# Row-wise expert weights, permuted normed rows and reordered first loads in a two-layer decoder trunk

## The chip, the cores and the metric

The kernel runs on one core of one Trainium2 chip. The metric is the device time of one execution in microseconds (us), as the median of several runs. A profile of one further execution gives the times of single instructions, counted from the start of its span. TensorE (PE) multiplies matrices, VectorE (DVE), ScalarE (ACT) and GpSimd (POOL) work on tiles, SyncE (SP) only issues DMAs; ScalarE and GpSimd issue DMAs as well, and all DMAs share 16 DMA engines. TensorE's granted clock has two levels, 1.2 and 2.4 GHz; the profile gives it as a share of the higher one.

## The reference, cut to what matters

512 tokens of 1024 features go through two layers. Layer 0 mixes with a convolution module beside stick-breaking attention, layer 1 with a gated MLP. Each layer then has cross-attention into 256 memory tokens, and a mixture of 16 experts (the best of 4 groups, the two best of its 4 experts). All in float32.

```python
def hier_moe(xn, wg, bg, we, be, w_gate, w_up, w_down):
    t = xn.reshape(bsz * s_len, d)
    lg = t @ wg + bg                                  # 4 groups: softmax, top 1
    le = (t @ we + be).reshape(n_tok, 4, 4)           # 4 experts a group: softmax, top 2
    ...                                               # gates (n_tok, 16), two of them not zero
    h = silu(einsum('td,edf->tef', t, w_gate)) * einsum('td,edf->tef', t, w_up)
    y = einsum('tef,efd->td', h * gates[:, :, None], w_down)

def reference(x, mem, ...):
    memn = rmsnorm(mem, mem_norm_g)
    h = x
    for i in range(2):
        xn = rmsnorm(h, norm_mix[i])
        h = h + (mixer_ab(xn, ...) if i == 0 else mixer_c(xn, ...))
        h = h + cross_attn(rmsnorm(h, norm_xa[i]), memn, ...)
        h = h + hier_moe(rmsnorm(h, norm_ffn[i]), ...)   # w_gate, w_up: (16, 1024, 256); w_down: (16, 256, 1024)
    return rmsnorm(h, final_norm_g)
```

## The kernel before, in words

**Tiles and precision.** Tokens are held as four tiles of 128 rows (`h`, [128, 4, 1024]). A product in float32 is made of three passes on rounded operands: each operand is split in a high part and the rest (`hi`, `lo`), and hi·hi, lo·hi and hi·lo are added up in PSUM. Weights come in granules of 1 MB ([128, 2048]): a ring of six slots (`raw`) is filled by SP, ScalarE copies a granule to its high part (`hi_part`, L1135), VectorE subtracts that to get the low part in place (`lo_part`, L1510), and TensorE multiplies (`granule`, L648). A slot is filled again when the granule six places earlier has been used (`w_used`).

**Order.** The order on each engine is written out by hand; engines wait for each other by semaphores. TensorE is given fill matmuls (`keep_clock(n)`, L625) where it would idle, so many at each place.

**Head.** SP issues the four loads of `x` (L406) and waits until the gain vectors and convolution taps are in (`vecs_loaded`, issued by ScalarE at L1124 and L1125), and then issues the weights. ScalarE issues the load of the memory tokens behind the taps; GpSimd issues eight narrow router loads (L502 to L508). TensorE does 16 fills, transposes the vectors and, in four pieces, the taps; VectorE copies both out of PSUM (`vecs_ready`, L1584), takes the square sums of tiles 2 and 3 (ScalarE those of 0 and 1), forms the factors with ScalarE's Sqrt (`roots`, L1158), and scales the rows (`norm_tiles`, L1558). After 14 fills TensorE transposes them (L663). ScalarE and VectorE split them to `a_hi` (L1172) and `a_lo` (L1568), both behind the first two weight granules in their order (`prep(2)`), and after 7 more fills the first granule runs.

**Router and experts.** `experts(l)` transposes `h`, multiplies it by the router weights, and works out on VectorE (`router`) which rows go to which expert, in a long run of small operations; TensorE in the meantime does other matmuls (layer 0) or fills (layer 1). Beside it VectorE scales the rows (`xn_tile`), GpSimd multiplies them by the norm gain into `xg` (L540) and stores them to DRAM (`xn_dram`, L543). SP holds a few expert loads until these multiplies are done (`xn_gained`), since they go into the same memory. Then, one block of 128 rows for each expert, GpSimd gathers rows from `xn_dram` by index (`xs`, L551), TensorE transposes them (L964), ScalarE and VectorE split them, TensorE multiplies by gate and up (`gate_up`, L976, 24 matmuls of 512 columns), VectorE forms the hidden product (L1922), TensorE transposes it (L983) and multiplies by the down weights (`down`, L999, 12 matmuls), and ScalarE stores the block to DRAM. GpSimd makes half of the down granule's low part (L566), and issues the gather two blocks ahead between those.

**Layout of the expert weights.** Row `k * 128 + p` of an expert's gate and up weights lies on partition `p`, so a granule takes 4 rows of 256 numbers for each partition, 1 KB runs, gate and up side by side in each row's 512 columns:

```python
rows = slice(part * GC * P, (part + 1) * GC * P)
return [pick(w)[:, rows, :].rearrange("o (k p) n -> p (o k) n", p=P) for w in (ex_w_gate, ex_w_up)]
...
eng.dma_start(d4[:, :, 0:FE], views[0]).then_inc(done, 16)
eng.dma_start(d4[:, :, FE:2 * FE], views[1]).then_inc(done, 16)
```

`load_expert` is called by SP for the stream, and by GpSimd for an overflow path that runs only when an expert has more than 128 rows.

Of the kernel before, what the change touches and what calls it, by code (L numbers as in the profile page):

```python
# [21 lines left out]
def trunk_program(nc, x, mem, mem_norm_g, norm_mix, norm_xa, norm_ffn, final_norm_g,  # L22
# [7 lines left out]
    P = 128  # L30
    _, T, D = x.shape
# [71 lines left out]
    family("xn", [(f"xn_{tag}", n) for tag, n in NORMS if tag not in LATE])  # L103
# [87 lines left out]
    xg = at("xg", [P, 2, D], fp32, 164 * K)  # L191
# [82 lines left out]
    tap_in = at("tap_in", [P, CH], fp32, 189 * K)  # L274
# [80 lines left out]
    def expert_views(l, e, part):  # L355

        pick = (lambda w: w[l, bass.ds(e, 1)]) if not isinstance(e, int) else (lambda w: w[l, e:e + 1])
        if part < 2:
            rows = slice(part * GC * P, (part + 1) * GC * P)
            return [pick(w)[:, rows, :].rearrange("o (k p) n -> p (o k) n", p=P) for w in (ex_w_gate, ex_w_up)]  # L360
        return [pick(ex_w_down).rearrange("o (k p) n -> p (o k) n", p=P)]

    def load_expert(eng, l, e, part, dst, done):
        views = expert_views(l, e, part)
        if part < 2:
            d4 = dst.rearrange("p (k n) -> p k n", k=GC)
            eng.dma_start(d4[:, :, 0:FE], views[0]).then_inc(done, 16)
            eng.dma_start(d4[:, :, FE:2 * FE], views[1]).then_inc(done, 16)
        else:
            eng.dma_start(dst.rearrange("p (k n) -> p k n", k=2), views[0]).then_inc(done, 16)  # L370
# [33 lines left out]
    def _(sp):  # L404
        for i in range(TT):
            sp.dma_start(h[:, i, :], x[0, i * P:(i + 1) * P, :]).then_inc(sem(f"x_loaded{i}"), 16)  # L406
        sp.wait_ge(*have("vecs_loaded", 16 * 8))
# [12 lines left out]
        def load_experts(l):  # L420
# [11 lines left out]
            sp.wait_ge(*have(f"xn_gained{l}", 2))  # L432
# [3 lines left out]
            sp.wait_ge(*have(f"xn_gained{l}", TT))  # L436
# [14 lines left out]
        for n in range(first["moe0"]):  # L451
            load(n)
        load_experts(0)
# [15 lines left out]
    def _(pool):  # L469
# [21 lines left out]
        for t, pattern, base, ch in ((iota4, [[1, NG]], 0, 0), (iota_b, [[1, NB]], 0, 0),  # L491
# [7 lines left out]
                       allow_small_or_imprecise_dtypes=True).then_inc(sem("router_consts"), 1)  # L499
        with nc.allow_non_contiguous_dma(reason="router weights are narrow"):  # L500
# [9 lines left out]

        pool.wait_ge(*have("vecs_ready", 2))
        nc.gpsimd.memset(conv_in[:, :, 0:PAD], 0.0).then_inc(sem("conv_padded"), 1)
# [11 lines left out]
        def moe(l):  # L524
# [10 lines left out]
            pool.wait_ge(*have(f"gain_loaded{l}", 16))  # L535
            for i in range(TT):
                pool.wait_ge(*have(f"xn_ffn{l}", i + 1))
                if i >= 2:
                    pool.wait_ge(*have(f"xn_stored{l}_{i % 2}", 16))
                nc.gpsimd.tensor_tensor(xg[:, i % 2, :], xn_tile(i), gain_b[:], ALU.mult  # L540
                                        ).then_inc(sem(f"xn_gained{l}"), 1)
                pool.wait_ge(*have(f"xn_gained{l}", i + 1))
                pool.dma_start(xn_dram[l][i * P:(i + 1) * P, :], xg[:, i % 2, :]  # L543
                               ).then_inc(sem(f"xn_stored{l}_{i % 2}"), 16)
# [74 lines left out]
    def _(pe):  # L619
# [68 lines left out]
        keep_clock(16)  # L688
        pe.wait_ge(*have("vecs_loaded", 16 * 8))
        nc.tensor.transpose(ps[:, 0, 0:NV], vec_in[0:NV, :], ident[0:NV, 0:NV]).then_inc(sem("vecs_in_psum"), 1)  # L690
        for m in range(CC):
            last = nc.tensor.transpose(ps[:, 1, m * TAPS:(m + 1) * TAPS], tap_in[0:TAPS, m * P:(m + 1) * P],
                                       ident[0:TAPS, 0:TAPS])
        last.then_inc(sem("vecs_in_psum"), 1)
# [3 lines left out]
        keep_clock(14)  # L698
        transposes("mix0")
        pe.wait_ge(*have("split_lo_mix0", 1))  # L700
        keep_clock(7, 0)
# [194 lines left out]
        def experts(l):  # L896
# [71 lines left out]
            def gate_up(e, part, granule_at):  # L968
# [3 lines left out]
                w = w_hi[:, hs, :], lo_at(slot)  # L972
                for kk in range(GC):
                    k = GC * part + kk
                    for c, (x_part, w_part) in enumerate(((xs_hi, w[0]), (xs_lo, w[0]), (xs_hi, w[1]))):
                        last = mm(ps[:, 2 + e, :], x_part[:, e, k, :], w_part[:, kk * BANK:(kk + 1) * BANK],  # L976
# [72 lines left out]
            with pe.If(n_over > 0):  # L1049

                with pe.Fori(0, OVERFLOW) as j:
# [7 lines left out]
                    for k in range(KD):  # L1059
                        last = mm(ps[:, 2, :], xs_full[:, k, :], over_w[k // GC][:, (k % GC) * BANK:(k % GC + 1) * BANK],  # L1060
                                  start=(k == 0), stop=(k == KD - 1))
# [1030 lines left out]
```

## Time and profile before

| | |
|---|---|
| time, median of 3 runs | 1253.22 us (1252.59 to 1255.63) |
| profiled execution | 1260.89 us, its span 1259.3 us |
| TensorE busy | 1138.2 us, 90% |
| VectorE busy | 781.9 us, 62% |
| ScalarE busy | 549.0 us, 44% |
| GpSimd busy | 219.4 us, 17% |
| mean granted clock of TensorE | 0.963 |
| DMA | 210.22 MB in 122764 packets, 73113 of them under 2 KB |
| `w_lo` on VectorE, L1510 | 144 operations, 2267 ns each |
| chain that ended last | TensorE 66%, DMA 12%, VectorE 9%, ScalarE 5%, issue 4%, GpSimd 3% |

Busy shares are averages over stages with different limits. Matmuls are pipelined, so that each lasts longer than the step from one to the next. The chain is followed back from the last instruction to what released it, step by step; "issue" is time in which the profile shows no cause. Idle time is put down to the releaser that came last.

### The profile page before, as it was taken

Reading aid. Unit: us, or ns where it says so; the run is one execution under the profiler, and the core shown is the slowest. Engines: PE = TensorE matmul, PEld = TensorE weight load, DVE = VectorE, ACT = ScalarE, POOL = GpSimd, SP = SyncE. Lnnn points to the kernel's source line nnn. Section 1 sums busy time; section 2 is a strip of 40 time slices with the busy share of each in tenths; the row PEclk is TensorE's granted clock in tenths of the full one; section 3 lists DMA queues with packets and bytes.
Section 4 is the critical chain, followed back from the end, with each engine's and each line's share of the span. In section 5 each row is a group of like instructions: output and inputs, shape, how many; then the busy total and the mean of one; then the engine's idle time right before and its main releaser. Section 6 shows DMA issues by size and latency. Waiting matters only on the chain.

```text
span 1259.3 us, 13960 instructions
## 1 busy us (share of the span) xinstructions
PE 1138.2 (90%) x5394; PEld 914.8 (73%) x5394; DVE 781.9 (62%) x878; ACT 549.0 (44%) x585; POOL 219.4 (17%) x145
## 2 busy tenths in 40 slices
PE   6999998988999999999899899999999989998880
PEld 5888885656787689777777678878776877776760
DVE  4359995572543436688798663653633276878765
ACT  4212345443323424377677443231323224777652
POOL 3000000000000003143344400030000042444433
PEclk8999998998999999999899999989999999999895
DMA  9232251000211126689999473322222355999625
GB/s 313 80 101 100 101 181 53 1 1 33 101 67 67 61 74 212 213 298 371 349 367 369 168 256 101 100 68 86 98 68 104 131 175 188 361 359 362 248 85 206
DMA packets 122764, 210.22 MB, mean 167 GB/s; under 512 B 7445, under 2 KB 73113, under 8 KB 122712
## 3 DMA queue, kind: packets, MB, share of 16 engines
q1 hardware_dynamic: 108064, 165.69, 38.5%
q0 software_dynamic: 9600, 25.89, 6.0%
q10 hardware_dynamic: 5048, 17.93, 3.6%
q8 instruction: 36, 0.59, 0.2%
q14 instruction: 16, 0.13, 0.0%
HBM read 194.79 MB, written 23.07 MB: 173 GB/s over the span
## 4 chain that ended last, share of the span: by engine, by line
PE 66%; DMA 12%; DVE 9%; ACT 5%; issue 4%; POOL 3%; ACTq 0%; DVEq 0%; POOLq 0%; SPq 0%
PE ps L648 42%; PE ps L976 6%; DMA xs<-xn_dram,tok_i 5%; DMA raw<-in_ex_w_down 4%; PE ps L999 3%; DVE w_lo L1510 3%; PE ps L869 2%; ACT w_hi L1135 2%; POOL w_lo L566 2%; PE ps L848 2%; PE ps L964 2%; DMA y_back<-ys_dram,slot_i 1%; PE ps L625 1%; PE ps L790 1%; PE ps L918 1%
## 5 line engine op out<-in xcount | busy, mean ns | idle before, releaser
L1510 DVE TENSOR_TENSOR w_lo<-raw,w_hi 128x2048 fp32r<-128x2048 f32 x144 | 325.5, 2267 | 116.9 <-ACT w_hi L1135 116.4
L1135 ACT ACTIVATE w_hi<-raw 128x2048 fp32r<-128x2048 f32 x144 | 275.3, 1917 | 206.0 <-PE ps L648 180.1
L648 PE MATMUL ps<-w_hi,a_hi 128*128 128x512 f32 x352 | 140.3, 399 | 7.4 <-DVE a_lo L1573 2.9
L648 PE MATMUL ps<-w_hi,a_lo 128*128 128x512 f32 x352 | 138.6, 394 | 0.0
L648 PE MATMUL ps<-w_lo,a_hi 128*128 128x512 f32 x352 | 138.4, 393 | 0.0
L648 PE MATMUL ps<-a_hi,w_hi 128*128 128x512 f32 x320 | 126.8, 396 | 4.3 <-DVE a_lo L1568 4.3
L648 PE MATMUL ps<-a_lo,w_hi 128*128 128x512 f32 x320 | 125.6, 392 | 0.0
L648 PE MATMUL ps<-a_hi,w_lo 128*128 128x512 f32 x320 | 125.4, 392 | 0.0
L566 POOL TENSOR_TENSOR w_lo<-raw,w_hi 128x1024 fp32r<-128x1024 f32 x27 | 82.5, 3057 | 179.3 <-ACT w_hi L1135 179.3
L976 PE MATMUL ps<-w_hi,xs_hi 128*128 128x512 f32 x256 | 104.9, 410 | 2.2 <-DVE w_lo L1510 1.1
L976 PE MATMUL ps<-w_hi,xs_lo 128*128 128x512 f32 x256 | 101.3, 396 | 0.0
L976 PE MATMUL ps<-w_lo,xs_hi 128*128 128x512 f32 x236 | 93.7, 397 | 0.0
L1578 DVE TENSOR_TENSOR h<-ps,h 128x512 f32<-128x512 f32 x32 | 21.0, 688 | 108.9 <-PE ps L648 108.9
L648 PEld LDWEIGHTS ps<-w_hi,a_hi 128*128 128x128 f32 x352 | 67.1, 191 | 22.4 <-issue 3.6
L1620 DVE SCALAR_TENSOR_TENSOR conv_acc<-conv_in,constants,conv_acc 128x512 f32<-128x512 f32 x120 | 80.8, 751 | 0.0
L648 PEld LDWEIGHTS ps<-w_hi,a_lo 128*128 128x128 f32 x352 | 67.2, 191 | 14.2 <-issue 0.5
L648 PEld LDWEIGHTS ps<-w_lo,a_hi 128*128 128x128 f32 x352 | 67.1, 191 | 14.2
L648 PEld LDWEIGHTS ps<-a_hi,w_hi 128*128 128x128 f32 x320 | 60.9, 190 | 17.7 <-DVE a_lo L1568 4.7
L529 POOL DMA_DIRECT2D mem_tok<-in_mem x1 | 0.7, 712 | 411.0 <-PE ps L869 411.0
L625 PE MATMUL ps<-before,ones_r 128*128 128x512 f32 x215 | 60.7, 440 | 11.3 <-DVE ones_r L1582 4.5
L648 PEld LDWEIGHTS ps<-a_lo,w_hi 128*128 128x128 f32 x320 | 60.8, 190 | 13.1 <-issue 0.5
L648 PEld LDWEIGHTS ps<-a_hi,w_lo 128*128 128x128 f32 x320 | 60.7, 190 | 12.9
(316 smaller groups left out, 2026.2 us busy)
## 6 DMA issues: line engine op xcount, KB each, us to landing
raw<-in_ex_w_gate SPq DMA_DIRECT2D x59, 512.0 KB, 7.5
raw<-in_ex_w_up SPq DMA_DIRECT2D x59, 512.0 KB, 10.3
raw<-in_ex_w_down SPq DMA_DIRECT2D x27, 1024.0 KB, 11.2
ys_dram<-y_sb ACTq DMA_DIRECT2D x32, 512.0 KB, 6.9
raw<-in_ab_w_in SPq DMA_DIRECT2D x10, 1024.0 KB, 7.7
raw<-in_xa_wk SPq DMA_DIRECT2D x8, 1024.0 KB, 5.0
raw<-in_xa_wv SPq DMA_DIRECT2D x8, 1024.0 KB, 5.1
raw<-in_xa_wq SPq DMA_DIRECT2D x8, 1024.0 KB, 5.0
```

Source lines behind the costliest of these rows:

```text
L566: nc.gpsimd.tensor_tensor(lo_at(ring_pos[n])[:, half], raw_at(ring_pos[n])[:, half], w_hi[:, n % SPLIT, half].bitcast(fp32), ALU.subtract) ...
L625: mm(ps[:, bank, :].rearrange("p (a n) -> p a n", n=P), ones_r[:], before[:].unsqueeze(1).to_broadcast([P, BANK // P, P]), start=True, sto ...
L648: last = mm(o, lhs, rhs, start=(k == 0 and c == 0), stop=(k == KD - 1 and c == 2))
L848: last = mm(ps[:, b, (i % 2) * M:(i % 2 + 1) * M], xq[:, 2 * hd + c, i * P:(i + 1) * P], kx[:, 2 * hd + c, :], start=(c == 0), stop=(c == 1))
L869: last = mm(ps[:, 6 + c2, :], vx[:, c, f0:f0 + P], xpt[:, hd % 2, c, :], start=(c == 0), stop=(c == MT - 1))
L964: last = nc.tensor.transpose(ps[:, k // 4, (k % 4) * P:(k % 4 + 1) * P], xs[:, s, k * P:(k + 1) * P], ident[:])
L976: last = mm(ps[:, 2 + e, :], x_part[:, e, k, :], w_part[:, kk * BANK:(kk + 1) * BANK], start=(k == 0 and c == 0), stop=(k == KD - 1 and c ...
L999: last = mm(ps[:, 5 + half, :], h_part[:, e, c, :], w_part[:, cut], start=(c == 0 and m == 0), stop=(c == 1 and m == 2))
L1135: A(w_hi[:, hs, :], raw_at(slot), ACT.Copy).then_inc(sem("w_hi_ready"), 1)
L1510: V.tensor_tensor(lo_at(slot)[:, 0:end], raw_at(slot)[:, 0:end], w_hi[:, hs, 0:end].bitcast(fp32), ALU.subtract).then_inc(sem("w_lo_ready" ...
L1578: V.tensor_tensor(h[:, i, cut], ps[:, 4 * s + i, :], h[:, i, cut], ALU.add).then_inc(sem(name), 1)
L1620: V.scalar_tensor_tensor(out=conv_acc[:, m, :], in0=conv_in[:, m, j:j + T], scalar=taps[:, m, j:j + 1], in1=conv_acc[:, m, :], op0=ALU.mul ...
```

## The change

**First loads.** SP no longer waits for the vectors. ScalarE issues the taps as 124 rows of 128 numbers in two loads, and no longer the memory tokens; SP issues those behind the third weight granule. Vectors and taps are transposed in one piece each into another PSUM bank, and ScalarE copies them out, between its square sums and its Sqrt. GpSimd issues the router loads after the second granule is used, and VectorE scales the router weights after most of the convolution. The fills are 14, 10 and 6 in place of 16, 14 and 7.

**Normed rows.** VectorE multiplies by factor and gain in one operation and writes column `8 p + k` of a row to place `k * 128 + p`; GpSimd only stores. SP's waits are for the stores.

**Expert weights.** Row `p * 8 + k` of gate and up lies on partition `p`, and row `p * 2 + k` of down, so that a partition's rows are contiguous in DRAM (4 and 8 KB). Gate and up fill one half of a granule each, and a matmul reads its 512 moving columns from both. The hidden product is written to places that fit the down rows.

```diff
-    family("xn", [(f"xn_{tag}", n) for tag, n in NORMS if tag not in LATE])
+    family("xn", [(f"xn_{tag}", n) for tag, n in NORMS if tag not in LATE and tag[:3] != "ffn"])
...
         if part < 2:
-            rows = slice(part * GC * P, (part + 1) * GC * P)
-            return [pick(w)[:, rows, :].rearrange("o (k p) n -> p (o k) n", p=P) for w in (ex_w_gate, ex_w_up)]
-        return [pick(ex_w_down).rearrange("o (k p) n -> p (o k) n", p=P)]
+            ks = slice(part * GC, (part + 1) * GC)
+            return [pick(w).rearrange("o (p k) n -> p (o k) n", p=P)[:, ks, :] for w in (ex_w_gate, ex_w_up)]
+        return [pick(ex_w_down).rearrange("o (p k) n -> p (o k) n", p=P)]
+    def gate_up_columns(w):
+        return w.rearrange("p (h k n) -> p k h n", h=2, k=GC)
+    def by_row_of_expert(tile, per):
+        return tile.rearrange("t (k p) -> t p k", k=per)
...
-            d4 = dst.rearrange("p (k n) -> p k n", k=GC)
-            eng.dma_start(d4[:, :, 0:FE], views[0]).then_inc(done, 16)
-            eng.dma_start(d4[:, :, FE:2 * FE], views[1]).then_inc(done, 16)
+            for half, view in enumerate(views):
+                eng.dma_start(dst[:, half * GC * FE:(half + 1) * GC * FE].rearrange("p (k n) -> p k n", k=GC), view
+                              ).then_inc(done, 16)
...
     def _(sp):
-        sp.wait_ge(*have("vecs_loaded", 16 * 8))
...
-            sp.wait_ge(*have(f"xn_gained{l}", 2))
+            sp.wait_ge(*have(f"xn_stored{l}_0", 16 * (TT // 2)))
             load(m + x0)
...
-            sp.wait_ge(*have(f"xn_gained{l}", TT))
+            sp.wait_ge(*have(f"xn_stored{l}_1", 16 * (TT // 2)))
...
         for n in range(first["moe0"]):
             load(n)
+            if n == 2:
+                sp.dma_start(mem_tok[:], mem[0].rearrange("(i p) d -> p i d", p=P)).then_inc(sem("mem_loaded0"), 16)
...
+        pool.wait_ge(*have("vecs_ready", 2))
+        nc.gpsimd.memset(conv_in[:, :, 0:PAD], 0.0).then_inc(sem("conv_padded"), 1)
+        pool.wait_ge(*have("w_used", 2))
         with nc.allow_non_contiguous_dma(reason="router weights are narrow"):
...
-            pool.wait_ge(*have(f"gain_loaded{l}", 16))
             for i in range(TT):
-                pool.wait_ge(*have(f"xn_ffn{l}", i + 1))
-                if i >= 2:
-                    pool.wait_ge(*have(f"xn_stored{l}_{i % 2}", 16))
-                nc.gpsimd.tensor_tensor(xg[:, i % 2, :], xn_tile(i), gain_b[:], ALU.mult
-                                        ).then_inc(sem(f"xn_gained{l}"), 1)
                 pool.wait_ge(*have(f"xn_gained{l}", i + 1))
-                pool.dma_start(xn_dram[l][i * P:(i + 1) * P, :], xg[:, i % 2, :]
-                               ).then_inc(sem(f"xn_stored{l}_{i % 2}"), 16)
+                pool.dma_start(xn_dram[l][i * P:(i + 1) * P, :], xn_tile(i)
+                               ).then_inc(sem(f"xn_stored{l}_{i // 2}"), 16)
...
-        keep_clock(16)
-        pe.wait_ge(*have("vecs_loaded", 16 * 8))
-        nc.tensor.transpose(ps[:, 0, 0:NV], vec_in[0:NV, :], ident[0:NV, 0:NV]).then_inc(sem("vecs_in_psum"), 1)
-        for m in range(CC):
-            last = nc.tensor.transpose(ps[:, 1, m * TAPS:(m + 1) * TAPS], tap_in[0:TAPS, m * P:(m + 1) * P],
-                                       ident[0:TAPS, 0:TAPS])
-        last.then_inc(sem("vecs_in_psum"), 1)
+        keep_clock(14)
+        pe.wait_ge(*have("vecs_loaded", 16 * 9))
+        nc.tensor.transpose(ps[:, 7, 0:NV], vec_in[0:NV, :], ident[0:NV, 0:NV])
+        nc.tensor.transpose(ps[:, 7, P:P + TAPS * CC], tap_in[0:TAPS * CC, :], ident[0:TAPS * CC, 0:TAPS * CC]
+                            ).then_inc(sem("vecs_in_psum"), 1)
         pe.wait_ge(*have("vecs_ready", 2))
-        keep_clock(14)
+        keep_clock(10)
         transposes("mix0")
         pe.wait_ge(*have("split_lo_mix0", 1))
-        keep_clock(7, 0)
+        keep_clock(6, 0)
...
-                w = w_hi[:, hs, :], lo_at(slot)
+                w = gate_up_columns(w_hi[:, hs, :]), gate_up_columns(lo_at(slot))
+                o = ps[:, 2 + e, :].rearrange("p (h n) -> p h n", h=2)
...
-                        last = mm(ps[:, 2 + e, :], x_part[:, e, k, :], w_part[:, kk * BANK:(kk + 1) * BANK],
+                        last = mm(o, x_part[:, e, k, :], w_part[:, kk],
...
-        act.dma_start(tap_in[0:TAPS, :], ab_conv_w[0]).then_inc(sem("vecs_loaded"), 16)
-        act.dma_start(mem_tok[:], mem[0].rearrange("(i p) d -> p i d", p=P)).then_inc(sem("mem_loaded0"), 16)
+        tap_rows = ab_conv_w[0].rearrange("t (c p) -> (t c) p", p=P)
+        for r0, r1 in ((0, 112), (112, TAPS * CC)):
+            act.dma_start(tap_in[r0:r1, :], tap_rows[r0:r1, :]).then_inc(sem("vecs_loaded"), 16)
...
+            if tag == "mix0":
+                act.wait_ge(*have("vecs_in_psum", 1))
+                copy_out("vecs_ready", vecs[:], ps[:, 7, 0:NV])
+                copy_out("vecs_ready", taps[:].rearrange("p c t -> p t c"),
+                         ps[:, 7, P:P + TAPS * CC].rearrange("p (t c) -> p t c", c=CC))
             if tag not in LATE and tag[:3] != "ffn":
                 roots(tag)
...
+                if tag[:3] == "ffn":
+                    V.scalar_tensor_tensor(out=by_row_of_expert(xn_tile(i), KD),
+                                           in0=src(i).rearrange("t (p k) -> t p k", k=KD), scalar=n_y[:, i:i + 1],
+                                           in1=gain_b[:].rearrange("t (p k) -> t p k", k=KD), op0=ALU.mult,
+                                           op1=ALU.mult).then_inc(sem(f"xn_gained{tag[3:]}"), 1)
+                    continue
...
-        dve.wait_ge(*have("vecs_in_psum", 2))
-        V.tensor_copy(vecs[:], ps[:, 0, 0:NV]).then_inc(sem("vecs_ready"), 1)
-        V.tensor_copy(taps[:].rearrange("p c t -> p (c t)"), ps[:, 1, 0:CC * TAPS]).then_inc(sem("vecs_ready"), 1)
         norm("mix0")
         norm_tiles("mix0")
         prep(2)
+        dve.wait_ge(*have("vecs_ready", 2))
         split("mix0", "split_hi_mix0", "split_lo_mix0")
...
-                V.tensor_tensor(hid[:, e, :], ps[:, 2 + e, FE:2 * FE], silu_g[:, e, :], ALU.mult
+                V.tensor_tensor(by_row_of_expert(hid[:, e, :], 2),
+                                ps[:, 2 + e, FE:2 * FE].rearrange("t (p k) -> t p k", k=2),
+                                silu_g[:, e, :].rearrange("t (p k) -> t p k", k=2), ALU.mult
```

The overflow path has the same changes of layout. The scaling of the router weights moves as a whole from ahead of the convolution to behind `conv(3)`.

## Rows read from the trace of the kernel before

**Rows 1.** chain that ended last, three pieces; start us, us, what.

```profile
4.23 8.83 DMA tap_in<-in_ab_conv_w
...
31.25 99.05 PE ps L648 x432
...
523.39 4.56 DMA xs<-xn_dram,tok_i
```

**Rows 2.** timeline, 0 to 31 us; start, us, engine, line, tile.

```profile
1.10 1.81 SPq L406 DMA_DIRECT2D h<-in_x  x4
...
4.48 6.31 PE L625 MATMUL ps<-before,ones_r 128*128 128x512 f32 x16 [4.48 <-DVE ones_r L1582]
...
8.68 1.28 ACT L1158 ACT_TABLE_LOAD   x1
...
14.55 5.93 PE L625 MATMUL ps<-before,ones_r 128*128 128x512 f32 x14 [0.52 <-DVE constants L1585]
...
17.14 0.20 ACT L1158 ACTIVATE constants<-constants 128x4 f32<-128x4 f32 x1 [7.17 <-DVE constants L1536]
...
19.07 1.92 ACT L1135 ACTIVATE w_hi<-raw 128x2048 fp32r<-128x2048 f32 x1 [1.72 <-DMA raw<-in_ab_w_in]
19.51 1.41 DVE L1558 TENSOR_SCALAR xn_more<-h,constants 128x1024 f32<-128x1024 f32 x2
...
20.32 1.91 PE L663 MATMUL ps<-constants,xn 128*128 128x128 f32 x16
...
24.89 2.29 DVE L1510 TENSOR_TENSOR w_lo<-raw,w_hi 128x2048 fp32r<-128x2048 f32 x1 [1.58 <-ACT w_hi L1135]
27.10 5.35 DVE L1568 SCALAR_TENSOR_TENSOR a_lo<-ps,constants,a_hi 128x512 fp32r<-128x512 f32 x8
...
27.90 3.35 PE L625 MATMUL ps<-before,ones_r 128*128 128x512 f32 x7 [3.92 <-DVE a_lo L1568]
```

**Rows 3.** timeline of VectorE in the first router.

```profile
491.84 3.26 DVE L1558 TENSOR_SCALAR xn_more<-h,constants 128x1024 f32<-128x1024 f32 x2
495.03 4.78 DVE L1510 TENSOR_TENSOR w_lo<-raw,w_hi 128x2048 fp32r<-128x2048 f32 x1
...
501.65 0.27 DVE L1791 TENSOR_REDUCE le<-e_tmp 128x16 f32<-128x64 f32 x1
...
514.90 0.22 DVE L1835 TENSOR_REDUCE slot_f<-rank 128x4 f32<-128x64 f32 x1
```

**Rows 4.** timeline of TensorE in the first router.

```profile
506.78 0.28 PE L648 MATMUL ps<-mem_hi,w_lo 128*128 128x256 f32 x1
...
509.70 0.47 PE L648 MATMUL ps<-w_hi,mem_hi 128*128 128x512 f32 x1 [1.54 <-DVE w_lo L1510]
```

**Rows 5.** timeline, all engines, second router.

```profile
1022.38 8.02 PE L625 MATMUL ps<-before,ones_r 128*128 128x512 f32 x34
...
1029.58 2.36 DVE L1801 TENSOR_TENSOR e_sum<-e,e 128x64 fp32r<-128x64 f32 x1
...
1032.00 0.30 PE L940 MATMUL ps<-e_sum,before 128*128 128x64 f32 x1 [1.60 <-DVE e_sum L1801]
```

**Rows 6.** windows, both expert loops: PE, PEld, DVE, ACT, POOL, clock, DMA.

```profile
548.00:700.00 152.00, 140.10 (x650) 111.44 (x650) 129.51 (x100) 107.37 (x100) 62.37 (x27) 0.98 0.99 349
1066.00:1220.00 154.00, 139.66 (x649) 111.44 (x650) 126.24 (x100) 107.53 (x99) 63.02 (x27) 0.98 0.83 289
```

**Rows 7.** DMA traffic at 572:574, 24:26 and 553:555 us, one row each.

```profile
DMA packets 696, 0.71 MB, mean 356 GB/s; under 512 B 28, under 2 KB 687, under 8 KB 696
...
DMA packets 412, 0.81 MB, mean 406 GB/s; under 512 B 16, under 2 KB 16, under 8 KB 412
...
DMA packets 221, 0.79 MB, mean 396 GB/s; under 512 B 3, under 2 KB 36, under 8 KB 221
```

**Rows 8.** waits, both expert loops: us in total, times, longest.

```profile
PE ps L964 <- DMA xs<-xn_dram,tok_i: 17.5, 14, 3.4
```

**Rows 9.** DMA issues, whole span: queue, count, median us to landing.

```profile
xs<-xn_dram,tok_i POOLq DMA_INDIRECT x32, 6.8
```

More of the change, by code:

```diff
@@ L190, in trunk_program @@
     gain_b = at("gain_b", [P, D], fp32, 76 * K)
-    xg = at("xg", [P, 2, D], fp32, 164 * K)
     xs_hi = at("xs_hi", [P, 2, KD, P], fp32r, 164 * K)
@@ L273, in trunk_program @@
     vec_in = at("vec_in", [P, P], fp32, 188 * K)
-    tap_in = at("tap_in", [P, CH], fp32, 189 * K)
+    tap_in = at("tap_in", [P, P], fp32, 189 * K)
     fg_b = at("fg_b", [P, D], fp32, 76 * K)
@@ L509, in _ @@
                                ).then_inc(sem("router_loaded"), 16)
-        pool.wait_ge(*have("vecs_ready", 2))
-        nc.gpsimd.memset(conv_in[:, :, 0:PAD], 0.0).then_inc(sem("conv_padded"), 1)
         def gather_results(l, blocks):
@@ L1059, in experts @@
                     for k in range(KD):
-                        last = mm(ps[:, 2, :], xs_full[:, k, :], over_w[k // GC][:, (k % GC) * BANK:(k % GC + 1) * BANK],
-                                  start=(k == 0), stop=(k == KD - 1))
+                        last = mm(ps[:, 2, :].rearrange("p (h n) -> p h n", h=2), xs_full[:, k, :],
+                                  gate_up_columns(over_w[k // GC][:])[:, k % GC], start=(k == 0), stop=(k == KD - 1))
                     last.then_inc(sem(f"over_products{l}"), 1)
@@ L1142, in prep, with copy_out @@
                 hi_part(d, ring_pos[d], ring_count[d], d % SPLIT)
+        def copy_out(name, dst, src, scale=1.0):
+            A(dst, src, ACT.Copy, scale=scale).then_inc(sem(name), 1)
         def squares(tag):
@@ L1176, in used @@
             act.wait_ge(*have("w_used", d + 1))
-        def copy_out(name, dst, src, scale=1.0):
-            A(dst, src, ACT.Copy, scale=scale).then_inc(sem(name), 1)
         squares("mix0")
@@ L1593, in _ @@
         prep(5)
-        dve.wait_ge(*have("router_loaded", 64 * NL))
-        for l in range(NL):
-            V.tensor_tensor(rt_w[:, l], rt_w[:, l],
-                            vecs[:, FFN_G + l * KD:FFN_G + (l + 1) * KD].unsqueeze(2).to_broadcast([P, KD, NG + NE]),
-                            ALU.mult).then_inc(sem("router_scaled"), 1)
         dve.wait_ge(*have("gate_done", 1))
@@ L1637, in _ @@
         conv(3)
+        dve.wait_ge(*have("router_loaded", 64 * NL))
+        for l in range(NL):
+            V.tensor_tensor(rt_w[:, l], rt_w[:, l],
+                            vecs[:, FFN_G + l * KD:FFN_G + (l + 1) * KD].unsqueeze(2).to_broadcast([P, KD, NG + NE]),
+                            ALU.mult).then_inc(sem("router_scaled"), 1)
         def z_part(hd):
@@ L1888, in experts @@
                     norm(f"ffn{l}")
+                    dve.wait_ge(*have(f"gain_loaded{l}", 16))
                     norm_tiles(f"ffn{l}", [0, 1])
@@ L1959, in experts @@
                     dve.wait_ge(*have(f"over_silu{l}", j + 1))
-                    V.tensor_tensor(hid[:, 0, :], ps[:, 2, FE:2 * FE], silu_g[:, 0, :], ALU.mult
+                    V.tensor_tensor(by_row_of_expert(hid[:, 0, :], 2),
+                                    ps[:, 2, FE:2 * FE].rearrange("t (p k) -> t p k", k=2),
+                                    silu_g[:, 0, :].rearrange("t (p k) -> t p k", k=2), ALU.mult
                                     ).then_inc(sem(f"over_hidden{l}"), 1)
```

## The prediction

> **What bounds the kernel now.** The page comes first: TensorE is busy 90% of the span and most of the chain is its plain matmuls, so time can only be won where that engine is held up. The chain in order of time shows three such places. At the head, the first granule's matmuls start only at 31.25 us, and then run for 99 us without a break, so a later or earlier start moves everything behind it [rows 1]. Before them the chain runs through the load of the convolution taps, 8.83 us from its issue at 4.23. In the two routers the chain goes through VectorE, where two tile operations of 0.71 us each (1.41 for two at the head) take 3.26, and one weight subtraction takes 4.78 in place of 2.29 [rows 2, 3]: these are the moments in which GpSimd multiplies the normed rows by the gain. In the two expert loops the table by stretches shows TensorE idle for 152.0 - 140.1 = 11.9 and 154.0 - 139.7 = 14.3 us, with a clock of 0.98, while the DMA engines are busy 0.99 and 0.83 of the stretch [rows 6]. The row of the waits says what ends much of that idle time: 14 waits for the gather of expert rows, 17.5 us in all [rows 8]. The gather lands 4.56 us after its issue on quiet queues, and 6.8 us in the median [rows 1, 9]. So the loops run at the edge of the DMA.
>
> The sum is made against the profiled execution, 1260.9 us (span 1259.3 and 1.6 around it); that is 7.7 us above the median of 1253.2, under 1%, so the differences are carried over unscaled.
>
> **Head.** Now: taps land at 13.06; two VectorE copies and its two square sums follow; Sqrt stands at 17.14; the last normed tile is done at 19.51 + 1.41 = 20.92, 3.6 us after Sqrt's end at 17.34; the second weight subtraction ends at 24.89 + 2.29 = 27.18; the low parts of the split follow at 5.35 / 8 = 0.67 us each; seven fills run from 27.90 to 31.25 [rows 1, 2].
>
> After: SP no longer waits. The x tiles are issued from 1.10, the weights right behind. At 406 GB/s (2 KB packets) [rows 7] the 2.1 MB of x and two weight granules of 1.05 MB need 10.3 us, so with some 2 us of start and landing both granules are there by 14. Fourteen fills at 6.31 / 16 = 0.394 us end at 4.48 + 5.5 = 10.0 [rows 2]. Whether the vector loads have landed by then no row shows. They are bounded by the old 13.06 from above, and from below they would have to land after x's first tiles; I take 10.0, since the router's narrow loads and the 1 MB of memory tokens leave this stretch and the taps become 124 short rows in place of 31 long ones. Two transposes and two ScalarE copies take about 1.2 us (a copy is bounded by the 0.20 of the 4-column Sqrt from below, and 1.92 / 16 = 0.12 more per 128 columns, from the weight copy) [rows 2]. VectorE's squares are done by then. ScalarE's table load of 1.28 us was hidden at 8.68 ahead of the old wait; now it stands behind the copies in program order, and I put all of it on the path. Sqrt then ends at 10.0 + 1.2 + 1.3 + 0.2 = 12.7, the tiles at 16.3, the two weight subtractions (ScalarE's 2 x 1.92 end at 16.5) at 16.3 + 2 x 2.29 = 20.9. TensorE's ten fills at 5.93 / 14 = 0.424 run from 11.3 to 15.5 and the transposes, 2 x 1.91, to 19.4, in time. The first low part is there at 21.6, six fills at 3.35 / 7 = 0.479 take 2.9, and the granule starts at 24.5: **6.7 us** earlier than 31.25. With the vector loads at 13.06 the same steps give 27.6, so 3.7; with the table load hidden, about 1 us more, 7.7.
>
> What moves with it: the memory tokens are SP's fourth megabyte behind x, landing at about 19, and ScalarE squares them behind the third weight copy, after 24; hidden, and a late landing would hold ScalarE, which TensorE needs only one granule later. GpSimd's eight router loads now wait for the second granule; what is queued behind them on GpSimd (the gain load) is not used for hundreds of us. VectorE's two router scalings go behind the convolution, where it waits for TensorE's first scores; without that cover they cost under 1 us together (each smaller than a 0.71 us tile).
>
> **Normed rows.** GpSimd's four multiplications per layer go. VectorE's four tile operations become two-tensor operations with a scattered output. The nearest rows: 0.67 us for 512 columns of such an operation with contiguous output [rows 2], so 1.3 for 1024; a reduction that reads with a stride takes 0.27 where a contiguous one of the same input takes 0.22 [rows 3], 0.8 ns for each of 64 elements, so as much as 2.1. I take 1.3 and keep 2.1. First router: two tiles cost 2.6 (4.2) in place of 3.26, the subtraction 2.29 in place of 4.78; VectorE has its assignment ready 2 to 5 us earlier. But TensorE's key matmuls run until 506.9 (506.78 and the 0.12 to the next) anyway; what goes is the 1.54 us wait ahead of 509.70 and a little before it [rows 4]: **1.7 us**, and 0 if scattered writes cost far more than 2.1. Second router: the assignment sum loses its stretch (2.36 against some 0.2), but the 34 fills end only at 1022.38 + 8.02 = 1030.4, and nothing starts before them: 1032.00 - 1030.4 = 1.6 [rows 5]; the 22 fills behind them no longer follow an idle engine, 0.4 more: **2.0 us**. SP's three late loads now wait for the landing of the stored rows in place of the multiply: each such wait is longer by a landing (4.56 to 6.8) and shorter by the multiplications; queued behind it are granules not touched before the first gather of 523.39 has landed [rows 1]. Zero.
>
> **Expert weights.** Gate and up rows go from 1 KB runs to 4 KB, down from 4 to 8 KB; bytes and DMA counts stay. Saturated traffic of 1 KB packets moved 356 GB/s, of 2 KB 406, of 4 KB 396 [rows 7]. Per expert 2.10 MB of gate and up take 5.89 us at 356 and 5.30 at 396: 0.59 less. The first and last expert of each loop aren't paced by DMA, so I count 24 of 28 steps: **14.2 us**. Bounds: 0 from below, or a loss (third rival); from above the idle time, 11.9 + 14.3, and 2% of 280 us of work for the clock, some 31 [rows 6]. The matmuls read the moving rows in two runs of 256: no cost, as the fills read theirs in four runs at 8.02 / 34 = 0.236 us each, where plain matmuls take 99.05 / 432 = 0.229 [rows 1, 5]. The hidden product's scattered write (256 elements, at 0.8 ns, 0.2 us a block) lies on VectorE, busy 129.5 of 152 us [rows 6]; it has cover, but little.
>
> Here the Trainium skill speaks against the change: "DMA: Bandwidth & Descriptors", section "Where 436 GB/s comes from", puts the HBM limit per core at about 358 GB/s, which would make 356 the ceiling and this term zero (1242.8 in all). The trace disagrees: 406 GB/s with 2 KB packets.
>
> Sum: 6.7 + 1.7 + 2.0 + 14.2 = 24.6; 1260.9 becomes 1236.3, and the median 1253.2 becomes **1228.6**, put at 1229.
>
> **Rivals.** *The loops keep their pace*: because runs longer than 1 KB are cut again when the DMA is built, or the limit lies elsewhere. For it: the DMA share in the second loop is only 0.83 [rows 6], so not all of it is rate. Against: the rates. 1253.2 - 10.4 = 1243. *The loops lose all their idle time*: a faster down load lets the row gather start earlier, and waits vanish together: 10.4 + 31 = 41, 1212. *The gather is served later*, on the other side: rows for TensorE queue behind weight packets; at 16 engines one takes 46 ns at 1 KB and 145 ns at 4 KB [rows 7]. The queueing now is 6.8 - 4.56 = 2.2 us; 69% of the weight time (5.89 of 8.54) is in packets that become 3.1 times longer, so 2.2 x 0.69 x 2.1 = 3.2 us more on each of 14 waits without slack [rows 8]: 45 us, 1253.2 - 24.6 + 45 = 1274. It decides from 1.8 us a wait. Against it: gathered rows are few and bring 4 KB packets of their own. The Trainium skill, "DMA: Bandwidth & Descriptors", section "Queues, rings and completion order", has each DMA engine take turns between queues by whole packets, which is this rival's mechanism; the trace shows that the gather queues, not by what.
>
> **Numbers.** Forecast 0.50 (its own range 1220 to 1238), pace kept 0.22, idle all gone 0.12, gather later 0.11, small mixtures near zero 0.05. A measurement of this kernel tells some 0.3% (3.8 us) from no change. Faster, then, 0.50 + 0.21 + 0.12 = 0.83, within 0.3% 0.06, slower 0.11. The range reaches from the case with all idle time gone to a head at its lower end with the pace kept (1253.2 - 7.4 = 1246) and a little over: 1212 to 1250.
>
> **What would show it.** Head: first L648 at about 24.5, table load behind the copies, vectors in before 10.0. Routers: VectorE's tiles at 1.3, no subtraction over 3 us there. Loops: few packets under 2 KB, DMA rates near 400 GB/s, waits for the gather well under 17.5 us. I am wrong if gathers land later than 6.8 in the median, if packets stay at 1 KB, or if the scattered tiles take over 2.1 us.

## The result and the profile after

The changed kernel takes 1246.27 us (median of 8 runs, 1240.67 to 1249.79), the kernel before 1254.43 beside it; the ratio is 0.9915, with a 95% interval of 0.9892 to 0.9938. Timed again in another set it was 0.9903 (0.9877 to 0.9930). So the gain is 11 to 12 us by the ratios (8.2 and 13.3 between the medians) in place of the 24.6 forecast, and the time is close to what the first rival gave (1243). Executions of one and the same kernel differ by up to 15 us (the kernel before took 1252.12 to 1267.05 in one set), with different clocks in them, so below ratios to the kernel before of the same set are compared, without two slow executions at a lower clock (1264.94 and 1464.12), and profiles only for where time lies inside one execution. The profiled execution after took 1240.97 us, span 1239.5.

The head, in three rows of the chain that ended last (start us, us, what) and six of the timeline of the kernel after (start, us, engine, line, form); they answer to [rows 1, 2].

```profile
4.61 6.31 DMA tap_in<-in_ab_conv_w
...
22.10 2.93 PE ps L627 x6
25.03 98.08 PE ps L650 x432
```

```profile
11.90 1.28 ACT L1168 ACT_TABLE_LOAD   x1
...
13.20 0.20 ACT L1168 ACTIVATE constants<-constants 128x4 f32<-128x4 f32 x1
...
15.57 1.41 DVE L1571 TENSOR_SCALAR xn_more<-h,constants 128x1024 f32<-128x1024 f32 x2
...
16.90 4.49 DVE L1517 TENSOR_TENSOR w_lo<-raw,w_hi 128x2048 fp32r<-128x2048 f32 x2
...
21.30 5.36 DVE L1581 SCALAR_TENSOR_TENSOR a_lo<-ps,constants,a_hi 128x512 fp32r<-128x512 f32 x8
22.10 2.93 PE L627 MATMUL ps<-before,ones_r 128*128 128x512 f32 x6 [3.34 <-DVE a_lo L1581]
```

The taps land at 10.92 in place of 13.06, the table load stands on the path as forecast, and each later step stands 0.4 to 0.7 us behind its forecast: the granule starts at 25.03, 6.2 us earlier than 31.25.

The routers, in rows of the timeline of the kernel after that answer to [rows 3 to 5]:

```profile
478.16 3.89 DVE L1566 SCALAR_TENSOR_TENSOR xn<-h,constants,gain_b 128x1024 f32<-128x1024 f32 x2
...
486.68 2.27 DVE L1517 TENSOR_TENSOR w_lo<-raw,w_hi 128x2048 fp32r<-128x2048 f32 x1
...
1015.82 0.22 DVE L1810 TENSOR_TENSOR e_sum<-e,e 128x64 fp32r<-128x64 f32 x1
```

```profile
499.36 0.50 PE L650 MATMUL ps<-w_hi,mem_hi 128*128 128x512 f32 x1 [0.32 <-ACT kx L1147]
...
1010.41 8.02 PE L627 MATMUL ps<-before,ones_r 128*128 128x512 f32 x34
1018.27 0.19 PE L940 MATMUL ps<-e_sum,before 128*128 128x64 f32 x1
```

No subtraction lasts 4.78 there any more, the sum of 2.36 takes 0.22, and TensorE's two waits of 1.54 and 1.60 are 0.32 and none. The scattered tile operations take 3.89 / 2 = 1.95 each, near the upper bound of 2.1 and not the 1.3 taken, and cost nothing there.

The expert loops: a row of the page, then a row of the waits, then one of the DMA issues, for the kernel after ([rows 7 to 9] before).

```profile
DMA packets 69636, 210.22 MB, mean 170 GB/s; under 512 B 7472, under 2 KB 7728, under 8 KB 65488
```

```profile
PE ps L964 <- DMA xs<-xn_dram,tok_i: 13.7, 15, 2.0
```

```profile
xs<-xn_dram,tok_i POOLq DMA_INDIRECT x32, 7.1
```

Packets under 2 KB fell from 73113 to 7728, so the runs were not cut again; but the waits for the gather are still there, 13.7 us over the whole span in place of 17.9 (the 17.5 of [rows 8] is of 548 to 1220 us alone), and the gather takes 7.1 in place of 6.8. What did go is ScalarE's waits for expert weights: 14.0 us for up and 6.9 for down in the kernel before, none in the kernel after. So the weights come sooner, and the loops don't use it. Here is what stands between two waits for the gather, one round of the chain of the kernel after:

```profile
569.46 3.02 PE ps L1000 x12
...
572.99 1.92 ACT w_hi L1137
574.99 3.44 POOL w_lo L568
578.58 7.38 DMA xs<-xn_dram,tok_i
586.00 1.09 PE ps L964 x8
...
590.08 2.85 PE ps L1000 x12
...
600.59 3.02 PE ps L1000 x12
```

Between the down products at 569.46 and 600.59 lie three blocks in 31.1 us. TensorE's own work for three is some 28.5 (a block is two groups of 12 matmuls at 2.75, the down product at 2.9 and the transposes, 1.1). The rest, of which the last row below shows 1.29 as TensorE's wait for the gather, is lost in a chain that holds no weight load: ScalarE's high part of a down granule, GpSimd's subtraction of half of it, and only then the gather, issued by the same engine. GpSimd, and TensorE's transposes, in the same stretch:

```profile
564.32 2.38 POOL L568 TENSOR_TENSOR w_lo<-raw,w_hi 128x1024 fp32r<-128x1024 f32 x1 [6.82 <-ACT w_hi L1137]
566.85 1.81 POOL L553 DMA_INDIRECT xs<-xn_dram,tok_i  x1
574.99 3.44 POOL L568 TENSOR_TENSOR w_lo<-raw,w_hi 128x1024 fp32r<-128x1024 f32 x1 [6.33 <-ACT w_hi L1137]
578.58 1.01 POOL L553 DMA_INDIRECT xs<-xn_dram,tok_i  x1
```

```profile
564.39 1.04 PE L964 MATMUL ps<-constants,xs 128*128 128x128 f32 x8
...
575.02 1.05 PE L964 MATMUL ps<-constants,xs 128*128 128x128 f32 x8
...
586.00 1.09 PE L964 MATMUL ps<-constants,xs 128*128 128x128 f32 x8 [1.29 <-DMA xs<-xn_dram,tok_i]
```

There are two buffers for gathered rows. The transposes at 564.39 free the one that the gather of 578.58 fills: it could be issued at 565.4 and is issued 13.2 us later, since GpSimd first waits 6.33 for the high part and then subtracts for 3.44. The Trainium skill, "DMA: Bandwidth & Descriptors", section "Anatomy of one DMA", says that the DMA engines wait on no semaphore and that a wait stands on the issuing engine before the DMA goes out. Here GpSimd's wait of 6.33 is for its subtraction, and the gather goes out only behind it.

### The profile page after: what moved, and what is told of

Its sections match the earlier page's. It is cut to its first block, busy times and chain, and to the rows that moved or that the text cites. A ratio compares the mean times of both kernels' runs of the same rounds, so it can differ in the third digit from the quotient of the medians.

```text
span 1239.5 us, 13930 instructions
## 1 busy us (share of the span) xinstructions
PE 1124.6 (91%) x5384; PEld 903.6 (73%) x5384; DVE 776.2 (63%) x876; ACT 547.4 (44%) x587; POOL 194.4 (16%) x137
## 2 busy tenths in 40 slices
DMA packets 69636, 210.22 MB, mean 170 GB/s; under 512 B 7472, under 2 KB 7728, under 8 KB 65488
## 4 chain that ended last, share of the span: by engine, by line
PE 67%; DMA 10%; DVE 8%; issue 6%; ACT 6%; POOL 3%; ACTq 0%; DVEq 0%; POOLq 0%
PE ps L650 44%; DMA xs<-xn_dram,tok_i 5%; PE ps L977 4%; PE ps L1000 3%; DMA ys_dram<-y_sb 3%; ACT w_hi L1137 3%; PE ps L869 2%; DVE w_lo L1517 2%; POOL w_lo L568 2%; PE ps L848 2%; PE ps L964 1%; DMA y_back<-ys_dram,slot_i 1%; PE ps L918 1%; PE ps L627 1%; PE ps L790 1%
## 5 line engine op out<-in xcount | busy, mean ns | idle before, releaser
L1517 DVE TENSOR_TENSOR w_lo<-raw,w_hi 128x2048 fp32r<-128x2048 f32 x144 | 318.2, 2217 | 99.5 <-ACT w_hi L1137 99.3
L650 PEld LDWEIGHTS ps<-w_lo,a_hi 128*128 128x128 f32 x352 | 66.8, 190 | 14.2
L650 PEld LDWEIGHTS ps<-a_lo,w_hi 128*128 128x128 f32 x320 | 61.1, 191 | 13.2 <-issue 0.5
L1362 ACT ACTIVATE xs_hi<-ps 128x1024 fp32r<-128x1024 f32 x32 | 32.9, 1028 | 80.8 <-PE ps L964 80.8
L1908 DVE TENSOR_TENSOR xs_lo<-ps,xs_hi 128x1024 fp32r<-128x1024 f32 x32 | 39.1, 1221 | 43.2 <-ACT xs_hi L1362 43.2
```

Source lines behind the costliest of these rows:

```text
L650: last = mm(o, lhs, rhs, start=(k == 0 and c == 0), stop=(k == KD - 1 and c == 2))
L1362: A(xs_hi[:, e].rearrange("p k n -> p (k n)"), ps[:, 0:2, :].rearrange("p a n -> p (a n)"), ACT.Copy).then_inc(sem(f"xs_hi{l}"), 1)
L1517: V.tensor_tensor(lo_at(slot)[:, 0:end], raw_at(slot)[:, 0:end], w_hi[:, hs, 0:end].bitcast(fp32), ALU.subtract).then_inc(sem("w_lo_ready" ...
L1908: V.tensor_tensor(xs_lo[:, e].rearrange("p k n -> p (k n)"), ps[:, 0:2, :].rearrange("p a n -> p (a n)"), xs_hi[:, e].rearrange("p k n -> ...
```

## The theories

**A**: the loops' pace is set by the place of the gather in GpSimd's order, behind the half subtraction of an earlier block. **B** (the prediction's): it is set by the rate of the DMA engines, and the layout gave only a part of what was forecast. **C** (its third rival): bigger packets hold the gather up and eat the gain.

## Layout and place of the gather, crossed

Four kernels in one set; the new layout with the late gather is the changed kernel, timed in two other sets. The early gather is this edit; one gather more is out before the first half subtraction, and each later one waits only for the transposes that free its buffer:

```diff
             gather(0)
             gather(1)
+            pool.wait_ge(*have(f"xs_t_in_psum{l}", 1))
+            gather(2)
             for b in range(NE):
-                if b + 2 < NE:
-                    pool.wait_ge(*have(f"xs_t_in_psum{l}", b + 1))
-                    gather(b + 2)
+                if b + 3 < NE:
+                    pool.wait_ge(*have(f"xs_t_in_psum{l}", b + 2))
+                    gather(b + 3)
                 ...   # GpSimd's half subtraction of block b
```

The old layout takes back the part "Expert weights" of the change and the permutation, and keeps head, routers and VectorE's multiplication:

```diff
-            return [pick(w).rearrange("o (p k) n -> p (o k) n", p=P)[:, ks, :] for w in (ex_w_gate, ex_w_up)]
+            return [pick(w)[:, rows, :].rearrange("o (k p) n -> p (o k) n", p=P) for w in (ex_w_gate, ex_w_up)]
...
-        return w.rearrange("p (h k n) -> p k h n", h=2, k=GC)
+        return w.rearrange("p (k h n) -> p k h n", h=2, k=GC)
...
-                    V.scalar_tensor_tensor(out=by_row_of_expert(xn_tile(i), KD), ...
+                    V.scalar_tensor_tensor(out=xn_tile(i), in0=src(i), scalar=n_y[:, i:i + 1], in1=gain_b[:], ...
```

> The changed kernel with the old layout of the expert weights (1 KB runs) and without the permutation; head, routers and the missing GpSimd multiplies stay as changed. Theory A (the loops' pace is set by the gather's place in GpSimd's order, 10.3 to 10.4 us a block with either layout): the same time as the changed kernel, 1241 to 1250, within 4 us of it. Theory B (the loops are paced by the DMA rate, and the layout gave only a part of what was forecast): 5 to 14 us above the changed kernel. Theory C (larger packets hold the gather up and eat the gain): below the changed kernel by up to 5 us.

> The changed kernel; GpSimd issues each gather ahead of its half subtraction of the block before, as soon as the transposes have freed the buffer, some 8 to 10 us earlier. Theory A: the 15 waits for the gather (13.7 us) go and the step falls from about 10.35 towards the 9.55 us of its matmuls: 10 to 22 us less, 1222 to 1236. Theory B: the DMA engines were busy 1.0 in layer 0's loop, so earlier gathers only make the weights later: within 4 us of the changed kernel.

> Old layout and early gather together, rest as changed. Theory A: as the early gather alone, within 4 us. Theory B: as the old layout alone. If the gather's place hides what the layout is worth, this one is 5 to 14 us slower than the early gather with the new layout, while the two layouts with the late gather differ by less than 4.

> The kernel before with nothing but the early gather. Theory A: 10 to 22 us below the kernel before. Theory B: within 4 us of it.

Measured:

```
                           median us   ratio to before (95%)
old layout, late gather     1247.23    0.9896 (0.9857 to 0.9936)
new layout, early gather    1233.19    0.9782 (0.9748 to 0.9816)
old layout, early gather    1246.74    0.9881 (0.9842 to 0.9919)
before, early gather        1253.39    0.9952 (0.9924 to 0.9980)
```

With the late gather the layout is worth nothing that can be told: 0.9896 without it, 0.9915 and 0.9903 with it. With the early gather it is worth 1246.74 - 1233.19 = 13.5 us in this set; against the early gather's second timing (0.9822) it is some 7. And the early gather is worth some 10 to 17 us with the new layout (0.9915 or 0.9903 against 0.9782 here and 0.9822 in the third set), and nothing that can be told with the old one (0.9896 against 0.9881); on the kernel before it gave 3 to 10, less than theory A wanted. So neither A nor B is right alone: two limits lie close together, each hides what lifting the other one is worth.

The profiles say the same, one execution each, with a clock of 0.99 to 1.00 in these stretches. Time from the transposes of the first block's gathered rows to those of the last, read from the timelines (us, layer 0's loop, layer 1's; where a kernel was profiled twice, both):

```
old layout, late gather     151.7   152.6
new layout, late gather     152.0   149.5      150.3   150.7
old layout, early gather    150.5   151.2
new layout, early gather    146.1   146.6      145.3   146.7
```

Over both loops either change alone takes off some 3 us of 304.3, and both together 12. (The step of 10.35 us in the expectations is that of the one round above; in the mean of the changed kernel's loops it is 10.0.)

The waits for the gather show that the edit does what it says; the first row is of the new layout with the early gather, the second of the old:

```profile
PE ps L966 <- DMA xs<-xn_dram,tok_i: 0.6, 1, 0.6
```

```profile
PE ps L966 <- DMA xs<-xn_dram,tok_i: 1.2, 2, 0.7
```

In the old layout the waits went too, and the time stayed: there the DMA held the loops. ScalarE's waits for expert weights (us in total, times, longest) show it, first the old layout, then the new, both with the early gather:

```profile
ACT w_hi L1139 <- DMA raw<-in_ex_w_up: 21.4, 19, 1.8
ACT w_hi L1139 <- DMA raw<-in_ex_w_down: 7.0, 15, 0.9
```

```profile
ACT w_hi L1139 <- DMA raw<-in_ex_w_up: 7.1, 8, 1.6
ACT w_hi L1139 <- DMA raw<-in_ex_w_down: 0.9, 2, 0.6
```

The table by stretches of layer 0's loop (us, then busy time of PE, PEld, DVE, ACT and POOL, clock, DMA share, GB/s), first the old layout, then the new, both with the early gather:

```profile
548.00:684.00 136.00, 124.60 (x584) 98.98 (x583) 109.54 (x91) 98.64 (x89) 52.10 (x25) 0.99 1.04 365
```

```profile
548.00:684.00 136.00, 128.36 (x613) 103.18 (x611) 112.86 (x95) 101.39 (x94) 69.95 (x26) 1.00 0.96 368
```

For the same traffic the DMA engines are busy 0.96 in place of 1.04: 1.04 / 365 against 0.96 / 368 is 8% less time for a byte, beside the 10% that [rows 7] gave for gate and up alone; layer 1's loop (1060 to 1180 us) has 0.89 at 339 GB/s against 1.00 at 350, 8% again. TensorE does 128.4 us of work in place of 124.6. That is B's mechanism, and with the gather out of the way it is worth 7 to 13.5 us, up to about as much as forecast. C falls as the cause: the gather's median is 6.6 us in the two kernels with the old layout and 7.3 here, 0.7 more where the rival put 3.2.

## The parts of the change, and the gather's place tried in another way

In a second set: the changed kernel again; the kernel before with nothing but the change's first loads and fills (the part "First loads" of the diff, as it stands there); and two more edits of the loops. In the first, VectorE makes the whole low part of a down granule, and the gather stays at its old place:

```diff
-                n = stream.index((l, b, 2))
-                ...
-                nc.gpsimd.tensor_tensor(lo_at(ring_pos[n])[:, half], raw_at(ring_pos[n])[:, half],
-                                        w_hi[:, n % SPLIT, half].bitcast(fp32), ALU.subtract
-                                        ).then_inc(sem(f"down_lo_pool{l}"), 1)
...
-                    lo_part(*entry(l, 3 * e + 4, i), end=GC * BANK // 2)
+                    lo_part(*entry(l, 3 * e + 4, i))
```

In the second, with the early gather, GpSimd makes the last quarter and no longer the last half:

```diff
-                half = slice(GC * BANK // 2, GC * BANK)
+                half = slice(3 * GC * BANK // 4, GC * BANK)
...
-                    lo_part(*entry(l, 3 * e + 4, i), end=GC * BANK // 2)
+                    lo_part(*entry(l, 3 * e + 4, i), end=3 * GC * BANK // 4)
```

> The changed kernel itself, beside the others of this set on one chip. Ratio to the kernel before 0.989 to 0.994, as in its first timing.

> The kernel before with nothing but the reordered first loads, the changed fills and what belongs to them (old layout, gain multiplied on GpSimd, late gather). The head's term was forecast at 6.7 us and the profiles show the first granule's matmuls 6.2 us earlier: 5 to 8 us below the kernel before, ratio 0.9937 to 0.996. If all that is left in the changed kernel is the head (the routers' 3.7 us lost again in the loops), its ratio equals that of the changed kernel.

> The changed kernel, the gather at its old place in GpSimd's order, but VectorE makes the whole low part of the down granules, so that no subtraction of 3.4 us stands ahead of a gather. Theory A (the gather's place behind the subtraction sets the pace): the gather is issued right behind the transposes, its waits go, and the time falls towards that of the early gather, 1230 to 1240, unless VectorE, 1.1 us longer a block and busy 127 of 152 us, takes the pace over (then 1240 to 1250, with the waits for the gather gone all the same). Theory that the early gather won by something else than the gather's place: the waits for the gather stay at 10 us or more.

> The early gather, and GpSimd makes a quarter of the down granule's low part in place of a half. With the early gather TensorE waits 7.0 us for GpSimd's subtraction and 7.0 us more in rows without a releaser at the same line: 5 to 12 us below the early gather if these are one wait and VectorE (0.55 us more a block) has cover, 1221 to 1228; the same as the early gather (1229 to 1237) if VectorE becomes the bound.

Measured:

```
                           median us   ratio to before (95%)
changed kernel again        1242.16    0.9903 (0.9877 to 0.9930)
head alone                  1248.82    0.9946 (0.9926 to 0.9967)
low part on VectorE alone   1232.01    0.9807 (0.9787 to 0.9827)
early gather, a quarter     1230.33    0.9810 (0.9786 to 0.9834)
```

The head is worth 0.0054 x 1255.5 = 6.8 us (4.1 to 9.3); 6.7 were forecast. It isn't all that is left: the changed kernel lies below it.

With the low part on VectorE no wait at the transposes is over 0.5 us, with the gather where it was in the order, and the time is that of the early gather, though the gather itself takes longer there (8.6 us in the median). So it is what stands ahead of the gather that mattered, as A says; this edit also ends TensorE's waits for GpSimd's half, so by itself it is weaker evidence than the early gather, which moves nothing but the gather:

```profile
PE ps L958 <- DMA xs<-xn_dram,tok_i: 0.6, 2, 0.5
```

The quarter was a miss: its ratio, 0.9810, is not below the early gather's (0.9782 in the first set, 0.9822 in the third). That is the time of the expectation's second branch, whose condition, VectorE as the bound, no run here tests. TensorE's wait for GpSimd did not shrink:

```profile
PE ps L1002 <- POOL w_lo L570: 8.7, 9, 1.9
```

It was 7.0 us with the half; the waits at the same line that have no releaser shrank, from 7.0 to 3.3. With the quarter GpSimd's operation takes 2.57 us in the mean, with the half 3.19: half the columns, four fifths of the time. The last section has a reason.

## The two terms that were left

In a third set: the low part on VectorE with the old layout, the early gather again, and the kernel before with nothing but the norm gain on VectorE:

```diff
-                nc.gpsimd.tensor_tensor(xg[:, i % 2, :], xn_tile(i), gain_b[:], ALU.mult
-                                        ).then_inc(sem(f"xn_gained{l}"), 1)
...
-                pool.dma_start(xn_dram[l][i * P:(i + 1) * P, :], xg[:, i % 2, :]
+                pool.dma_start(xn_dram[l][i * P:(i + 1) * P, :], xn_tile(i)
...
+                if tag[:3] == "ffn":
+                    V.scalar_tensor_tensor(out=xn_tile(i), in0=src(i), scalar=n_y[:, i:i + 1], in1=gain_b[:],
+                                           op0=ALU.mult, op1=ALU.mult).then_inc(sem(f"xn_gained{tag[3:]}"), 1)
+                    continue
```

> The kernel with VectorE making the whole low part of the down granules (no subtraction ahead of a gather on GpSimd), but with the old layout of the expert weights. Theory A+B (two limits close to one another, the gather's place and the DMA rate; the layout lifts only the second): the waits for the gather go, but the 1 KB packets pace the loops, so the time stays near that of the old layout, 1240 to 1248, ratio 0.986 to 0.991, 8 to 15 us above the same kernel with the new layout. Theory A alone: the same as with the new layout, ratio 0.979 to 0.983.

> The kernel before with nothing but the norm gain multiplied on VectorE (one operation with factor and gain, contiguous output, no multiplication on GpSimd; the stores straight from the normed rows). The routers were forecast at 1.7 + 2.0 us: 2 to 6 us below the kernel before, ratio 0.995 to 0.998, which the interval may just tell from 1.

> The changed kernel with the early gather again, beside the two above on one chip: ratio 0.975 to 0.982.

Measured:

```
                            median us   ratio to before (95%)
old layout, low on VectorE   1241.10    0.9870 (0.9838 to 0.9903)
norm gain on VectorE alone   1253.85    0.9955 (0.9933 to 0.9978)
early gather again           1235.92    0.9822 (0.9789 to 0.9856)
```

The norm gain alone is worth 0.0045 x 1257.6 = 5.7 us (2.8 to 8.4), where 3.7 were forecast for the routers. Head and norm gain together make 0.9946 x 0.9955 = 0.9901, and the changed kernel has 0.9903 and 0.9915: nothing is left for the layout.

With the low part on VectorE the old layout has 0.9870 and the new one 0.9807, some 8 us between them, from two sets whose intervals just miss each other (0.9838 against 0.9827). The crossing says the same thing a second time, at the lower end of the 8 to 15 us expected; by the profiles the two loops together take 301.7 us with the old layout and 294.3 with the new.

## Why the prediction was wrong

**Head**: right in its mechanism, and in its size as far as it was measured: 6.7 forecast, 6.8 with an interval of 4.1 to 9.3, and 6.2 in the profiles. The vectors landed 0.9 us later than taken, and the steps behind made up half of that; that the medians agree to 0.1 is luck.

**Routers and normed rows**: the stretches went as forecast. The term was 2 us low, within its interval of 2.8 to 8.4. The scattered tile operation was taken at 1.3 and took 2.0 in the mean of eight (1.28 with contiguous output, in the kernel with the norm gain alone); it was hidden, so nothing followed from it.

**Expert weights**: this is the step that failed, "so I count 24 of 28 steps: 14.2 us". The rate was right in kind: there are 7 to 13.5 us in the layout, and the early gather shows them. The count was wrong, and with the gather where it was the layout gave 0 as far as the ratios tell and some 3 us by the profiles: it took for granted that a step which the DMA paces has nothing close behind the DMA. (Nor does its reason give 24: without the first and last expert of each loop 28 of 32 are left.) The step behind it was the gather's place. The row of waits [rows 8] was read as a matter of the DMA ("a faster down load lets the row gather start earlier, and waits vanish together"), and its 17.5 us were neither followed back to what the gather itself waited for nor put on the other side of the sum. The chain of the kernel before had it, in four rows that the prediction did not use:

```profile
580.80 12.26 DMA raw<-in_ex_w_down
...
593.08 1.93 ACT w_hi L1135
...
595.08 3.44 POOL w_lo L566
...
598.67 8.96 DMA xs<-xn_dram,tok_i
```

The first row is the weights' rate; the other three stand in the chain after as well, behind the down products in place of a load. A load that lands earlier leaves them as they are, 1.9 + 3.4 + 7.4 us in series once in three blocks.

**The rivals**: "the loops keep their pace" came true with the second of its reasons (the limit lies elsewhere), at 0.22, and 1243 was its time. What was put for it, a DMA share of 0.83 in the second loop, was misread: that window runs past the last loads, and from 1060 to 1180 us the share before is 1.02. "The gather is served later" had its effect, 0.5 to 0.7 us a gather, and a fifth of its price; so the prediction's sign "gathers land later than 6.8 in the median" came true (7.1), though it isn't what held the loops. Weighed with it was the rule of taking turns by whole packets in the Trainium skill, "DMA: Bandwidth & Descriptors", section "Queues, rings and completion order"; the gather's medians, 6.6 and 7.3, fit it at that small size, and no run here shows what the gather queues behind. "All idle time gone" (1212) was not reached by any kernel here; the lowest median is 1230.33.

**Settled and open**: that the layout's gain is in the loops and is hidden by the gather's place is shown, in two ways of freeing the gather. Why the early gather gave some 6 us on the kernel before (0.9952) and 2 or none on the old layout with the new head (0.9881 against 0.9896) stays open; the intervals allow one and the same value. What makes TensorE wait at the down product in the kernels with the early gather stays open too; with the low part on VectorE alone it still waits there for 13.6 us with no releaser in the profile.

A version that beats both kernels is the changed one with the early gather, 0.9782 and 0.9822 of the kernel before.

## What to carry to other kernels

When a wait is taken away, follow the chain one round further and ask what the next limit would be if the first were gone: where two limits of nearly the same period stand in a loop, lifting one shows next to nothing, and an experiment has to lift both. A DMA that an engine issues waits behind the arithmetic of that engine; put the issue ahead of whatever it doesn't depend on. And a wait "for a DMA" is only the last row of its cause: compare when the DMA was issued with when its buffer came free.

## What the runs showed of the hardware

GpSimd's half subtraction and VectorE's half subtraction of the same granule don't run beside each other. Four rows of the timeline of the new layout with the early gather, two of each engine:

```profile
1108.13 2.38 POOL L570 TENSOR_TENSOR w_lo<-raw,w_hi 128x1024 fp32r<-128x1024 f32 x1 [4.86 <-ACT w_hi L1139]
...
1108.37 3.23 DVE L1519 TENSOR_TENSOR w_lo<-raw,w_hi 128x1024 fp32r<-128x1024 f32 x1
...
1118.75 1.23 DVE L1519 TENSOR_TENSOR w_lo<-raw,w_hi 128x1024 fp32r<-128x1024 f32 x1 [0.24 <-ACT w_hi L1139]
1118.81 3.45 POOL L570 TENSOR_TENSOR w_lo<-raw,w_hi 128x1024 fp32r<-128x1024 f32 x1 [6.33 <-ACT w_hi L1139]
```

Whoever starts first takes its own 2.38 or 1.23 us; the other, starting 0.24 or 0.06 later, takes 3.23 or 3.45, and both pairs end 3.5 us after the first start, which is about the sum of 2.38 and 1.23. The Trainium skill, "SBUF — State Buffer", section "Who interferes with whom", has this as an exclusive lock: a VectorE operation with two inputs in SBUF and a GpSimd operation that reads SBUF block each other for a whole instruction. The rows agree. It fits the quarter's miss, since what GpSimd gives up is added to VectorE's part ahead of it (argued from these rows, not tried), and it means that splitting one subtraction over these two engines gains nothing where the halves meet: VectorE makes the whole of a granule of 2048 columns in 2.29.

Beside it, two numbers: a scattered output costs VectorE 0.7 us for 1024 columns (2.0 against 1.28) and 0.20 for 256 (0.62 against 0.42 in the hidden product, as forecast); and the DMA engines kept 368 GB/s over 136 us of the loop. The Trainium skill's 358 GB/s for HBM per core ("DMA: Bandwidth & Descriptors", section "Where 436 GB/s comes from") was no ceiling here, as these 368, which have stores in them, the 406 of [rows 7] and the gain from the layout show.
